# Pitch of the moving blocks of merged, h_a, y_b and u: 1280 bytes instead of 1344

## The chip, the core and the metric

One core of a Trainium2 chip runs the whole kernel as one program. The metric is the device time in microseconds (us) of one execution, median over runs. The engines of the core work side by side: TensorE (PE in the profile, its weight loads are PEld), VectorE (DVE), ScalarE (ACT), GpSimd (POOL) and the DMA queues, which SyncE (SP) feeds. TensorE's granted clock is one of two levels, 1.2 and 2.4 GHz; a value of 1.00 in the profile is 2.4 GHz. SBUF is the on-chip memory of 128 partitions in which all operands lie; a byte address below is an address within a partition, the same in every one.

## What is computed

One inference step of a decoder layer for 272 prompt tokens (16 of them internal meta tokens) and 64 sample tokens, 336 columns in all, of which 320 go on after the recurrent part. Cut to what matters here:

```python
xn = rmsnorm(x, g_mix);  z = xn @ w_in + b_in          # 2048 -> 11272 columns, split below
h, state = mlstm(q, k, v, ig, lf)                      # 4 heads of 256
h_a = sigmoid(zo) * h                                  # 1024 wide
y_b = zb * conv(zc * zu)                               # 1024 wide
merged = sigmoid(zga) * (h_a @ p_a) + sigmoid(zgb) * (y_b @ p_b)   # 2048 wide
x = x + merged @ w_o
u = relu(rmsnorm(x, g_ffn) @ w_up)                     # 2048 -> 8192
x = x + (u * u) @ w_down                               # 8192 -> 2048
```

## The kernel before

**Tiling.** Activations lie transposed: a tile such as `x_high` is [128 partitions, 16 blocks, T = 336 columns of fp32r]. Block k holds features 128k to 128k+127, a column is a token. Every large product is made in three parts to keep fp32 accuracy: weights and activations are each split into a high and a low half, and the product is high*high + high*low + low*high. Weights come in units of 512 KB (4 blocks of 128 rows by 256 columns) into a ring of four slots `raw`; ACT makes the high half (`w_high`, line 645), DVE the low half (`w_low`, line 1003), and PE multiplies.

**One unit on PE.** `blocks` (it calls `product`, line 1541) runs, for each of two output blocks b and each of four blocks k: weights `w_high` with the high activations, the same weights with the low activations, then `w_low` with the high activations. That is a triplet of matmuls, each 128x128 by 320 moving columns (1280 bytes of each partition), accumulated in PSUM; 24 matmuls are a unit. `unit` waits only for `low_done`, that is for the weights of the unit.

**Stages that the change touches.** After the four heads there is `merge`, eight groups of four accumulations: two over `x_high`/`x_low` (the gates, four units each), one over `h_a_high`/`h_a_low` and one over `y_b_high`/`y_b_low` (two units each). Then comes the product with w_o, eight accumulations over `merged_high`/`merged_low` (32 units). The MLP runs four chunks; in each, `up` makes 2048 of the 8192 hidden features from `x_high`/`x_low` (32 units) and `down` takes them from `u_high`/`u_low` (32 units). Between them ACT and DVE write `u_high` and `u_low`, two blocks at a time (lines 935 and 1469); the same is done for `merged` at lines 900 and 1410 and for h_a and y_b at lines 875, 876 and 1379. The order on each engine is written out by hand, with semaphores; PSUM accumulators alternate, so an accumulation is emptied while the next one runs.

**Where the blocks lie.** T is 336 and TO is 320. The tiles `merged_high` (line 235) to `u_low` (line 247) are declared with T columns a block, a pitch of 1344 bytes, but only the first TO columns are written and read (`c0 = 0`). `x_high` and `x_low` have the same pitch, are used with all 336 columns by the key and value products, and by the stages named above from column T0 = 16 on, 64 bytes into each block. The allocator places tiles one behind the other at multiples of 32 bytes. In the program of before, `w_high` is at 32896, `w_low` at 49280, `x_high` at 87168, `x_low` at 108672, `merged_high` and `u_high` at 139136, `h_a_high` at 160640, `h_a_low` at 171392, `y_b_high` at 182144, `y_b_low` at 192896, `merged_low` at 203648 and `u_low` at 160640: each is 128 more than a multiple of 256. A weight block is 512 bytes, so each weight block starts at 128 in its 256 bytes too. A pitch of 1344 is 5 times 256 plus 64, so block k of u starts at 128, 192, 0, 64 (k = 0 to 3 of a unit) and so on in turn, counted modulo 256; a block of x read from column 16 starts at 192, 0, 64, 128.

Of the kernel before, what the change touches and what calls it, by code (L numbers as in the profile page):

```python
# [26 lines left out]
F32R = mybir.dt.float32r  # L27
ALU = mybir.AluOpType
ACT = mybir.ActivationFunctionType
P = 128  # L30
# [12 lines left out]
def build(nc, x_prompt, x_sample, state_C, state_n, state_m, state_conv, meta, g_mix, w_in, b_in,  # L43
# [7 lines left out]
    CW = w_conv.shape[2]  # L51
# [5 lines left out]
    T = TP + TS  # L57
    TO = T - T0
    KB = D // P
    assert DK == GC and DV == GC and H * DV == CW == H * GC and D % (P * UK) == 0  # L60
    assert T <= 512 and TP % P == NMETA and TS <= P and TAPS == 3
    MW = H * DV
# [57 lines left out]
    with ExitStack() as ctx:  # L120
# [3 lines left out]
        def tile(stack, name, shape, dt=F32):  # L124
            return stack.enter_context(nc.sbuf_tensor(name, shape, dt))
# [106 lines left out]
        heads.close()  # L232

        with ExitStack() as st:
            mgh = tile(st, "merged_high", [P, KB, T], F32R)
            hah = tile(st, "h_a_high", [P, MW // P, T], F32R)
            hal = tile(st, "h_a_low", [P, MW // P, T], F32R)
            ybh = tile(st, "y_b_high", [P, CW // P, T], F32R)
            ybl = tile(st, "y_b_low", [P, CW // P, T], F32R)
            with ExitStack() as early:  # L240
                clast = tile(early, "conv_last", [(TAPS - 1) * (1 + NB), CW])
            mgl = tile(st, "merged_low", [P, KB, T], F32R)
        sga, sgb = tmp[:, :, 0:TO], sqacc[:]
        hT = sqacc
        with ExitStack() as st:
            uh = tile(st, "u_high", [P, KB, T], F32R)
            ul = tile(st, "u_low", [P, KB, T], F32R)
            yo = tile(st, "y_out", [P, 3, D])
            ur = tile(st, "u_relu", [P, GB, TO])
            uq = tile(st, "u_squared", [P, GB, TO])  # L250
# [1704 lines left out]
```

## Time and profile before

| | us |
|---|---|
| median of 3 runs | 1842.74 (1842.59 to 1842.75) |
| profiled execution, span from first to last instruction | 1840.9 |
| PE busy | 1830.1 (12561 matmuls) |
| PEld busy | 1826.5 |
| DVE busy | 948.7 |
| ACT busy | 708.3 |
| POOL busy | 40.9 |
| all matmuls at line 1541 on the chain that ended last | 97% of the span |

The granted clock of TensorE is 0.999 over the span. The span leaves out what lies ahead of the first and behind the last instruction: the median is 1.84 us above the profiled span. A matmul's duration in the trace (about 310 ns) is from its start to its modelled end and overlaps the next one; what a matmul costs is the time from its start to the start of the next, about 146 ns for 320 columns. The timeline view prints starts rounded to 10 ns.

### The profile page before, as it was taken

What the parts mean: (1) busy time and instruction counts of PE and PEld (TensorE: products, weight loads), DVE (VectorE), ACT (ScalarE), POOL (GpSimd) and SP (SyncE); (2) the same over time, 40 slices, a digit from 0 to 9 for tenths busy, and PEclk for the clock granted to TensorE, in tenths of its full rate; (3) what the DMA queues carried; (4) which work ended last, traced back from release to release, by engine and by line L of the source; (5) the groups of instructions that cost most, each with busy time, mean ns of one, the idle gap of its engine ahead of it and who ended that gap; (6) DMA issues with size and microseconds to landing.
All of it is one profiled execution on the core that took longest, in us unless ns stands there. A gap on an engine that the chain in (4) does not pass through costs nothing.

```text
span 1840.9 us, 33605 instructions
## 1 busy us (share of the span) xinstructions
PE 1830.1 (99%) x12561; PEld 1826.5 (99%) x12561; DVE 948.7 (52%) x1078; ACT 708.3 (38%) x863; POOL 40.9 (2%) x87
## 2 busy tenths in 40 slices
PE   9999999999999999999999999999999999999998
PEld 8999999999999999999999999999999999999998
DVE  6665656565644444445565544454445544455543
ACT  6444454545433333333433333333223333333433
POOL 2001000000100000000000000000000000000000
PEclk9999999999999999999999999999999999999999
DMA  8555667685654554544454444444444544444442
GB/s 230 149 137 184 190 194 218 190 229 172 189 151 145 152 150 146 150 156 150 137 159 150 148 148 150 151 145 159 149 148 138 158 150 151 148 154 149 137 158 93
DMA packets 293652, 292.86 MB, mean 159 GB/s; under 512 B 10742, under 2 KB 291222, under 8 KB 293608
## 3 DMA queue, kind: packets, MB, share of 16 engines
q1 hardware_dynamic: 282260, 282.12, 50.6%
q10 hardware_dynamic: 11044, 9.81, 1.6%
q8 instruction: 29, 0.48, 0.1%
q0 software_dynamic: 304, 0.34, 0.1%
q14 instruction: 15, 0.12, 0.0%
HBM read 280.05 MB, written 12.17 MB: 159 GB/s over the span
## 4 chain that ended last, share of the span: by engine, by line
PE 99%; DMA 0%; SPq 0%; issue 0%; ACT 0%
PE ps L1541 97%; DMA x_tok<-in_x_prompt_dram 0%; PE ps L1879 0%; PE ps L1563 0%; PE ps L1696 0%; PE ps L1697 0%; PE ps L1766 0%; PE ps L1768 0%; SPq L414 0%; PE ps L1759 0%; SPq L416 0%; PE ps L1760 0%; PE ps L1762 0%; PE ps L1814 0%; PE ps L1747 0%
## 5 line engine op out<-in xcount | busy, mean ns | idle before, releaser
L1003 DVE TENSOR_TENSOR w_low<-raw,w_high 128x1024 fp32r<-128x1024 f32 x511 | 619.2, 1224 | 589.4 <-ACT w_high L645 586.3
L645 ACT ACTIVATE w_high<-raw 128x1024 fp32r<-128x1024 f32 x511 | 533.0, 1056 | 670.5 <-PE ps L1541 663.6
L1541 PE MATMUL ps<-x_low,w_high 128*128 128x320 f32 (+2 forms) x2432 | 753.9, 310 | 0.0
L1541 PE MATMUL ps<-x_high,w_low 128*128 128x320 f32 (+2 forms) x2432 | 751.5, 309 | 0.0
L1541 PE MATMUL ps<-x_high,w_high 128*128 128x320 f32 (+2 forms) x2432 | 750.9, 309 | 0.2 <-ACT w_high L677 0.2
L1541 PEld LDWEIGHTS ps<-x_high,w_high 128*128 128x128 f32 x2432 | 456.7, 188 | 1.0 <-issue 0.6
L1541 PEld LDWEIGHTS ps<-x_high,w_low 128*128 128x128 f32 x2432 | 457.5, 188 | 0.0
L1541 PEld LDWEIGHTS ps<-x_low,w_high 128*128 128x128 f32 x2432 | 456.5, 188 | 0.1
L1541 PE MATMUL ps<-u_low,w_high 128*128 128x320 f32 x1024 | 317.2, 310 | 0.0
L1541 PE MATMUL ps<-u_high,w_low 128*128 128x320 f32 x1024 | 315.8, 308 | 0.0
L1541 PE MATMUL ps<-u_high,w_high 128*128 128x320 f32 x1024 | 314.1, 307 | 0.0
L1541 PEld LDWEIGHTS ps<-u_high,w_low 128*128 128x128 f32 x1024 | 193.0, 189 | 0.0
L1541 PEld LDWEIGHTS ps<-u_high,w_high 128*128 128x128 f32 x1024 | 192.4, 188 | 0.0
L1541 PEld LDWEIGHTS ps<-u_low,w_high 128*128 128x128 f32 x1024 | 192.1, 188 | 0.0
L1541 PE MATMUL ps<-merged_low,w_high 128*128 128x320 f32 x256 | 79.3, 310 | 0.0
L1541 PE MATMUL ps<-merged_high,w_low 128*128 128x320 f32 x256 | 78.9, 308 | 0.0
L1541 PE MATMUL ps<-merged_high,w_high 128*128 128x320 f32 x256 | 78.5, 307 | 0.0
L935 ACT ACTIVATE u_high<-u_squared 128x640 f32 (+1 forms) x32 | 23.7, 740 | 140.2 <-DVE u_squared L1467 140.2
L1541 PEld LDWEIGHTS ps<-merged_high,w_low 128*128 128x128 f32 x256 | 48.3, 189 | 0.0
L1541 PEld LDWEIGHTS ps<-merged_high,w_high 128*128 128x128 f32 x256 | 48.1, 188 | 0.0
L1541 PEld LDWEIGHTS ps<-merged_low,w_high 128*128 128x128 f32 x256 | 48.0, 188 | 0.0
L1504 DVE TENSOR_TENSOR x_T<-ps,x_T 128x640 f32 (+1 forms) x31 | 25.6, 825 | 42.1 <-PE ps L1541 42.1
(317 smaller groups left out, 1151.7 us busy)
## 6 DMA issues: line engine op xcount, KB each, us to landing
raw<-in_w_in_dram SPq DMA_DIRECT2D x175, 512.0 KB, 3.8
raw<-in_w_up_dram SPq DMA_DIRECT2D x128, 512.0 KB, 3.9
raw<-in_w_down_dram SPq DMA_DIRECT2D x128, 512.0 KB, 3.4
raw<-in_w_o_dram SPq DMA_DIRECT2D x32, 512.0 KB, 3.5
C_state<-in_state_mlstm_C_dram SPq DMA_DIRECT2D x16, 512.0 KB, 6.7
raw<-in_state_mlstm_C_dram SPq DMA_DIRECT2D x16, 512.0 KB, 4.0
out_dram<-C_state ACTq DMA_DIRECT2D x8, 1024.0 KB, 7.6
raw<-in_p_a_dram SPq DMA_DIRECT2D x16, 512.0 KB, 4.3
```

The source lines that it names most:

```text
L645: a.activation(wh[:, s % RING], raw[:, s % RING], ACT.Copy).then_inc(high_done, 1)
L935: a.activation(uh[:, ds(GB * j, GB), 0:TO], uq[:], ACT.Copy).then_inc(s_uh, 1)
L1003: v.tensor_tensor(wl[:, s % RING], raw[:, s % RING], wh[:, s % RING].bitcast(F32), ALU.subtract).then_inc(low_done, 1)
L1504: v.tensor_tensor(x2, ACC[pair][:, :, 0:TO], x2, ALU.add).then_inc(evacuated, 1)
L1541: return pe.matmul(out, lhsT, rhs, start=start, stop=stop)
```

## The change

Seven tiles are declared with TO = 320 columns a block instead of T = 336. A block is then 1280 bytes long and the next block follows at once. No instruction is added, removed or moved, and the slices `[:, k, 0:TO]` of all readers and writers stay as they are. `conv_last` isn't changed itself, but it and all tiles declared behind a shortened one start earlier.

```diff
         with ExitStack() as st:
-            mgh = tile(st, "merged_high", [P, KB, T], F32R)
-            hah = tile(st, "h_a_high", [P, MW // P, T], F32R)
-            hal = tile(st, "h_a_low", [P, MW // P, T], F32R)
-            ybh = tile(st, "y_b_high", [P, CW // P, T], F32R)
-            ybl = tile(st, "y_b_low", [P, CW // P, T], F32R)
+            mgh = tile(st, "merged_high", [P, KB, TO], F32R)
+            hah = tile(st, "h_a_high", [P, MW // P, TO], F32R)
+            hal = tile(st, "h_a_low", [P, MW // P, TO], F32R)
+            ybh = tile(st, "y_b_high", [P, CW // P, TO], F32R)
+            ybl = tile(st, "y_b_low", [P, CW // P, TO], F32R)
             with ExitStack() as early:
                 clast = tile(early, "conv_last", [(TAPS - 1) * (1 + NB), CW])
-            mgl = tile(st, "merged_low", [P, KB, T], F32R)
+            mgl = tile(st, "merged_low", [P, KB, TO], F32R)
...
         with ExitStack() as st:
-            uh = tile(st, "u_high", [P, KB, T], F32R)
-            ul = tile(st, "u_low", [P, KB, T], F32R)
+            uh = tile(st, "u_high", [P, KB, TO], F32R)
+            ul = tile(st, "u_low", [P, KB, TO], F32R)
```

The shortened tiles are 20480 and 10240 bytes a partition instead of 21504 and 10752. All four sizes are multiples of 256, so every start above stays 128 more than a multiple of 256, and with a pitch of 1280 = 5 times 256 every block starts there.

## Rows read from the trace of the kernel before

**Rows 1.** The page: busy time of TensorE, and the last chain by line.

```profile
PE 1830.1 (99%) x12561; PEld 1826.5 (99%) x12561; DVE 948.7 (52%) x1078; ACT 708.3 (38%) x863; POOL 40.9 (2%) x87
PE 99%; DMA 0%; SPq 0%; issue 0%; ACT 0%
```

**Rows 2.** Waits of PE: waiting line, releaser, us in total, times, longest.

```profile
PE ps L1549 <- POOL ident L539: 1.6, 1, 1.6
...
PE ps L1541 <- ACT w_high L677: 0.2, 1, 0.2
```

**Rows 3.** Two stretches: length, busy us of PE, PEld, DVE, ACT, POOL, clock, DMA.

```profile
1153.24:1265.46 112.22, 112.22 (x771) 112.22 (x769) 56.71 (x54) 37.52 (x39) 0.00 (x0) 1.00 0.48 150
1265.46:1377.68 112.22, 112.22 (x771) 112.22 (x770) 47.41 (x42) 34.44 (x33) 0.00 (x0) 1.00 0.47 150
```

**Rows 4.** Groups by form: operand read, shape, count, busy us, mean ns, idle.

```profile
L1541 PE MATMUL ps<-u_high,w_high 128*128 128x320 f32 x1024 | 314.1, 307 | 0.0
...
L1541 PE MATMUL ps<-merged_high,w_high 128*128 128x320 f32 x256 | 78.5, 307 | 0.0
...
L1541 PE MATMUL ps<-h_a_high,w_high 128*128 128x320 f32 x128 | 39.3, 307 | 0.0
L1541 PE MATMUL ps<-y_b_high,w_high 128*128 128x320 f32 x128 | 39.3, 307 | 0.0
```

**Rows 5.** Timeline of PE: start us, duration us; first, one, last triplet of u.

```profile
1041.03 0.30 PE L1541 MATMUL ps<-u_high,w_high 128*128 128x320 f32 x1
...
1272.48 0.30 PE L1541 MATMUL ps<-u_high,w_high 128*128 128x320 f32 x1
...
1826.10 0.31 PE L1541 MATMUL ps<-u_high,w_high 128*128 128x320 f32 x1
```

**Rows 6.** Line 1541 by short windows, blocks of u: count, duration ns min/median/max, starts.

```profile
L1541 PE MATMUL ps<-u_high,w_high x1: 304/304/304, 1272.5 to 1272.5; 128*128 128x320 f32 x1
L1541 PE MATMUL ps<-u_low,w_high x1: 309/309/309, 1272.6 to 1272.6; 128*128 128x320 f32 x1
L1541 PE MATMUL ps<-u_high,w_low x1: 309/309/309, 1272.8 to 1272.8; 128*128 128x320 f32 x1
...
L1541 PE MATMUL ps<-u_high,w_high x1: 304/304/304, 1272.9 to 1272.9; 128*128 128x320 f32 x1
L1541 PE MATMUL ps<-u_low,w_high x1: 310/310/310, 1273.1 to 1273.1; 128*128 128x320 f32 x1
L1541 PE MATMUL ps<-u_high,w_low x1: 308/308/308, 1273.2 to 1273.2; 128*128 128x320 f32 x1
...
L1541 PE MATMUL ps<-u_high,w_high x1: 307/307/307, 1273.3 to 1273.3; 128*128 128x320 f32 x1
L1541 PE MATMUL ps<-u_low,w_high x1: 308/308/308, 1273.5 to 1273.5; 128*128 128x320 f32 x1
L1541 PE MATMUL ps<-u_high,w_low x1: 309/309/309, 1273.6 to 1273.6; 128*128 128x320 f32 x1
...
L1541 PE MATMUL ps<-u_high,w_high x1: 312/312/312, 1273.8 to 1273.8; 128*128 128x320 f32 x1
L1541 PE MATMUL ps<-u_low,w_high x1: 312/312/312, 1273.9 to 1273.9; 128*128 128x320 f32 x1
L1541 PE MATMUL ps<-u_high,w_low x1: 307/307/307, 1274.1 to 1274.1; 128*128 128x320 f32 x1
```

**Rows 7.** The same view of x_high with w_high, blocks k = 0, 1, 2, 3.

```profile
L1541 PE MATMUL ps<-x_high,w_high x1: 304/304/304, 1160.3 to 1160.3; 128*128 128x320 f32 x1
...
L1541 PE MATMUL ps<-x_high,w_high x1: 307/307/307, 1160.7 to 1160.7; 128*128 128x320 f32 x1
...
L1541 PE MATMUL ps<-x_high,w_high x1: 312/312/312, 1161.1 to 1161.1; 128*128 128x320 f32 x1
...
L1541 PE MATMUL ps<-x_high,w_high x1: 304/304/304, 1161.6 to 1161.6; 128*128 128x320 f32 x1
```

**Rows 8.** ACT's group at line 935, MLP stages: busy us, mean ns, idle, releaser.

```profile
L935 ACT ACTIVATE u_high<-u_squared 128x640 f32 x25 | 18.5, 740 | 109.8 <-DVE u_squared L1467 109.8
```

## Prediction

> **What bounds the kernel now.** I read the page first: TensorE is busy for 1830.1 of 1840.9 us, and 99% of the chain that ended last is on it [rows 1]. DVE and ACT stand at 52% and 38%. The list of PE's waits says whether the matmuls ever stop for anything: it has four lines, of which the longest is 1.6 us and the last is 0.2 us, all at the start of the kernel [rows 2]. So from then on the time is the number of matmuls times the spacing of their starts, and only a change of that spacing can move it. The table of stretches shows this for a stage over x (up, the first of the two rows) and one over u (down, the second): 112.22 us each, PE busy throughout, the clock at 1.00, that is 2.4 GHz [rows 3]. Each holds 768 matmuls (32 units of 24; the view counts those that overlap its ends as well), so a start follows the last after 112.22/768 = 146.1 ns, and a triplet takes 438.4 ns. At 2.4 GHz, 320 columns are 133.3 ns: some 13 ns of each matmul are something other than columns, and this is what a layout could change.
>
> **How many matmuls are touched.** The groups by form give 1024 matmuls of u_high with w_high, 256 of merged, 128 of h_a and 128 of y_b, all at a mean of 307 ns [rows 4]. Each stands for a triplet: 1536 triplets, 4608 of 12561 matmuls. The products over x aren't touched.
>
> **What the change does to their operands.** It leaves the instructions alone and moves the start of each moving block. Before, the blocks of a unit start at 128, 192, 0 and 64 bytes in their 256; after, all start at 128. So the question is whether the spacing depends on where a block starts, and what it is at 128.
>
> **Reading the blocks apart.** The trace does show a dependence. Single matmuls, taken from one unit of u that begins at 1272.48 [rows 5], have these durations, in order (high*high, low activations, low weights): block 0 304, 309, 309 ns, sum 922; block 1 304, 310, 308, sum 922; block 2 307, 308, 309, sum 924; block 3 312, 312, 307, sum 931 [rows 6]. The mean of the four is 924.75. A duration includes a pipeline that overlaps the next matmul, so differences matter, not the sums. Is it the block's number (that is, the weight slice beside it) or its start address? The stage over x answers: there the same four addresses fall on other numbers, since x is read from 64 bytes on. Its high*high matmuls take 304, 307, 312, 304 ns for blocks 0 to 3 [rows 7], which start at 192, 0, 64 and 128. Sorted by address both stages agree: 128 gives 304, 192 gives 304, 0 gives 307, 64 gives 312. Blocks 0 to 3 of the next unit start 5376 bytes on, 256 more than a multiple of 512, and show the same pattern, so only the place in 256 bytes counts.
>
> **Working out the gain.** The spacing itself, from the starts: over all 1024 triplets of u, from the one at 1041.03 to the one at 1826.10 [rows 5], sorted by block (256 starts of each, 255 for the last block), the timeline's starts give 434.3, 437.6, 436.5 and 445.0 ns a triplet, mean 438.4. These starts are rounded to 10 ns, and since the pattern repeats, the rounding doesn't average out fully. The starts that the trace holds in whole ns give 435.1, 437.4, 436.7 and 444.3, mean 438.4; I take these. The step from the mean to block 0, whose start all blocks then have, is 3.3 ns by these; 2.75 ns by the durations (924.75 - 922); 4.0 ns by the rounded starts. Sum: 1536 x 3.3 ns = 5.1 us, with bounds 4.2 and 6.1.
>
> What the trace of before doesn't show is two neighbouring triplets at the same address: there every triplet starts 64 bytes further on in its 256 than the last. The spacing from the third matmul of a triplet to the next triplet's first is in question. Nearest rows: within a triplet the second and third matmul are at the same address and change weights as well; at address 128 that spacing is 146.7 ns in the ns starts, and the boundary spacing is between 146.2 and 147.4 ns for all four addresses. So I take 146.7 ns, no change. The other change within a triplet at 128, first to second matmul, where the weights stay the same, takes 141.7 ns; if the boundary fell to this, each triplet would be 5.0 ns shorter again. The long side is the 149.2 ns of the same step at address 64, 2.5 ns more, or 3.8 us, which would leave a gain of 1.3 us.
>
> **The rest of the change.** The writers of the tiles put two blocks of 320 columns at a time; the blocks are now contiguous. ACT's takes 740 ns, with ACT idle 109.8 us in all ahead of it, waiting for DVE [rows 8]; DVE is busy 47.41 of 112.22 us in the down stage and 56.71 in the up stage [rows 3]. Whatever a contiguous write saves or costs is off the path: nothing at PE waits for it [rows 2]. For cover: a pair of blocks written at the end of up is read by the fourth unit of down, three units or 3 x 3.5 = 10.5 us later. Would the cover go, each of the 32 writes could cost at most its 0.74 us, 24 us in all; I take none. A weight split has to keep up with a unit of 3.48 instead of 3.51 us; at a share near one half on DVE it does. The order of waits, the queues and the DMAs are the same, and the kernel's last part, behind 1826.39, works on other tiles.
>
> So the profiled span goes from 1840.9 to 1835.8 us, and the time, which stands 1.84 us above it, from 1842.74 to **1837.6 us**.
>
> **A rule that speaks against it.** The spacing by address is what rows 6 and 7 show. The Trainium skill, "TensorE: Matmul & The Clock Gate", section "Wait — 56ns, not 53.3ns?", has a fixed floor instead: columns over 2.4 GHz plus about 2.5 ns, whatever the address. By that rule an estimate for 320 columns is 135.8 ns, and the change would bring nothing. The trace disagrees twice: 146.1 ns, and 8 ns between the shortest and the longest duration of one form. And "SBUF — State Buffer", section "Who interferes with whom", gives TensorE two independent read ports for moving operand and weights, by which the slower rival below couldn't happen; no row here shows the ports.
>
> **Rivals.**
> - *Nothing.* The spread between blocks is a phase shift in a pattern whose mean is set elsewhere (weight loads, for instance, with PEld busy for 1826.5 us [rows 1]): what block 3 loses, others catch up, and with all blocks alike the mean stays 438.4 ns. For it: the means over x and over u are equal to 0.01 us in 112.22 [rows 3]. Against it: both stages have the same four addresses, so they'd be equal in my case too. Time 1842.7.
> - *Faster by more.* The boundary spacing falls to 141.7 ns: 8.3 ns a triplet, 1536 x 8.3 = 12.7 us, 1830.0 us. For it: an address that stays the same may be what the short step is about. Against it: the step from second to third matmul has the same address too, and takes 146.7.
> - *Slower.* Moving blocks and weight blocks now always start at the same place of their 256 bytes, and reads of a triplet's end meet the load of the next weights on the same memory bank at each boundary. Price: each triplet like the slowest one seen, 444.3 - 438.4 = 5.9 ns, 9.1 us, 1851.8 us. It decides as soon as the boundary costs over 3.3 ns more than 146.7, for then the gain is eaten. Against it: block 0 of u stands at the same place as its weights and is the fastest of all, and block 3 of x likewise is at 304 [rows 6, 7].
>
> **How the numbers follow.** My case gets 0.68, with a range of its own from 1836.0 to 1841.4 (gain 6.7 to 1.3: the upper bound of the step with a little more, and the long side of the boundary). Faster by more 0.12, nothing 0.11, slower 0.09. To hold 8 in 10 the range takes in my case and the faster rival: 1829.8 to 1841.4. A measurement of this kernel can tell about 0.2%, 3.7 us, from no change, so the bound is 1839.05 us: of my case some 0.07 lies above it. Faster 0.61 + 0.12 = 0.73, same 0.11 + 0.07 = 0.18, slower 0.09.
>
> **What would show it.** In the profile after, a down stage should last 256 x 435.1 = 111.4 us instead of 112.2, the w_o stage the same, an up stage 112.2 still. All high*high matmuls of u should last 304 ns and none 312. If the blocks of u are alike but the stage lasts 112.2, it is the first rival; with 110.1 us the second; with over 112.2 the third. The prediction is wrong at its root if durations of u still differ from block to block, or if PE gets waits in the list that had none.

## The result, and the profile after

The changed kernel takes 1845.13 us (median of 19 runs, 1844.75 to 1845.83) against 1842.63 us of the kernel before in the same runs: a ratio of 1.0013, 95% interval 1.0007 to 1.0019. It is slower by 2.5 us, a little over a tenth of a per cent. I had forecast 1837.6 us, 5.1 us less, with a range up to 1841.4.

The page says where not to look. TensorE is busy for as many matmuls and has as few waits; DVE and ACT do as much as before (948.7 and 708.3 us there). The first line is the span, the others answer to [rows 1]:

```profile
span 1843.4 us, 33605 instructions
...
PE 1834.2 (100%) x12561; PEld 1830.6 (99%) x12561; DVE 948.9 (51%) x1078; ACT 708.5 (38%) x863; POOL 40.9 (2%) x87
```

The list of PE's waits has one line left, the first of [rows 2], at the very start, so nothing new stands in PE's way.

The table of stretches shows the place of the loss. The rows are the product with w_o over merged, then an up stage over x and a down stage over u, which answer to [rows 3] (columns as there; each stretch runs from the start of the stage's first matmul to that of the next stage's first):

```profile
816.01:928.65 112.64, 112.64 (x770) 112.64 (x769) 59.79 (x64) 44.48 (x54) 0.00 (x0) 1.00 0.47 149
...
1154.43:1266.65 112.22, 112.22 (x770) 112.22 (x769) 56.71 (x54) 37.52 (x39) 0.00 (x0) 1.00 0.48 150
1266.65:1379.29 112.64, 112.64 (x770) 112.64 (x769) 47.38 (x42) 34.44 (x33) 0.00 (x0) 1.00 0.47 149
```

The up stage stays at 112.22 us, 438.3 ns for each of its 256 triplets. The stages over merged and u went from 112.22 to 112.64 us, 440.0 ns a triplet. (Levels like these are worked out so in what follows: the length of a stage over its triplets, for h_a and y_b the mean from the first start to the last of each of the eight groups.) y_b and seven of h_a's eight groups are at 440.0 too (438.3 and 438.6 before). The sum is 1536 triplets x 1.67 ns = 2.6 us, all of the loss.

Within a triplet the blocks are now all alike. The view of line 1541 by short windows, blocks 0 and 3 of one unit of u, where [rows 6] had 304, 309, 309 and 312, 312, 307 ns:

```profile
L1541 PE MATMUL ps<-u_high,w_high x1: 309/309/309, 1273.7 to 1273.7; 128*128 128x320 f32 x1
L1541 PE MATMUL ps<-u_low,w_high x1: 309/309/309, 1273.8 to 1273.8; 128*128 128x320 f32 x1
L1541 PE MATMUL ps<-u_high,w_low x1: 309/309/309, 1274.0 to 1274.0; 128*128 128x320 f32 x1
...
L1541 PE MATMUL ps<-u_high,w_high x1: 309/309/309, 1275.0 to 1275.0; 128*128 128x320 f32 x1
```

So block 3 got faster, as forecast, but block 0 got slower though its address didn't change: its first matmul takes 309 ns where it took 304, at the same place of the same tile. That can't be if a place has a price of its own. By the starts in whole ns, the step from the first matmul of a triplet to the second, 141.7 ns before at this place, is 147.0 on average over u now; the other two, 146.7 before, are 146.7 and 146.3.

### The profile page after: what moved, and what is told of

It reads as the page before. It is cut to its first block, busy times and chain, and to the rows that moved or that the text cites. A ratio compares the mean times of both kernels' runs of the same rounds, so it can differ in the third digit from the quotient of the medians.

```text
span 1843.4 us, 33605 instructions
## 1 busy us (share of the span) xinstructions
PE 1834.2 (100%) x12561; PEld 1830.6 (99%) x12561; DVE 948.9 (51%) x1078; ACT 708.5 (38%) x863; POOL 40.9 (2%) x87
## 4 chain that ended last, share of the span: by engine, by line
PE 99%; DMA 0%; SPq 0%; ACT 0%; issue 0%
PE ps L1541 98%; PE ps L1563 0%; PE ps L1879 0%; PE ps L1697 0%; PE ps L1696 0%; PE ps L1766 0%; DMA x_tok<-in_meta_tokens_dram 0%; PE ps L1768 0%; PE ps L1759 0%; PE ps L1760 0%; PE ps L1762 0%; PE ps L1747 0%; PE ps L1814 0%; PE ps L1918 0%; ACT y_out L984 0%; SPq L414 0%
```

## The experiments

"Place" means a block's start address counted modulo 256. All kernels but two (the old pitch with pads, and one part alone, which start from the kernel before) are the changed kernel with other paddings or pitches. "64 on" and "64 back" say that the low half of a tile starts 64 bytes above or below its high half, counted so; a stage's level is its mean time for a triplet. Each stage is read by itself, so one kernel tries several layouts, with the reservation that a stage can also be moved by what ran ahead of it, as is seen below. The line of `product` moves down by the number of added lines.

**Moving whole tiles.**

```diff
+            tile(st, "pad_mh", [P, 32])
             mgh = tile(st, "merged_high", [P, KB, TO], F32R)
+            tile(st, "pad_hh", [P, 48])
...
+            tile(st, "pad_yh", [P, 56])
...
+            tile(st, "pad_ml", [P, 24])
...
+            tile(st, "pad_uh", [P, 48])
             uh = tile(st, "u_high", [P, KB, TO], F32R)
```

> The changed kernel, pitch 1280, with pads that move whole tiles: in their 256 bytes all blocks of u start at 64, of merged at 0, of h_a at 192, of y_b at 160 (in the changed kernel all at 128). Theory A, neighbours: the spacing depends on how a block's place in its 256 bytes differs from that of the block read just before; equal places give 146.7 ns wherever they are. Expected: 146.7 ns (440.0 a triplet) in all four stages, 1845.1 us. Rival B, own place, as my prediction had it: each place has its own price. Expected: u 444.3 ns a triplet, merged 436.7, h_a 437.4, so 1024 x 4.3 = 4.4 us more in u and 1.2 us less elsewhere, about 1848.3 us.

Measured: 1846.67 us. All four stages at 440.0 ns a triplet, u at place 64 included, as theory A said. Rival B, the theory of my prediction, wanted 444.3 there and falls. But the time is 1.6 us above theory A's, and the stretches show that the rest is in stages that weren't touched (up and down, the second chunk):

```profile
1154.77:1267.40 112.63, 112.63 (x770) 112.63 (x769) 56.70 (x54) 37.62 (x39) 0.00 (x0) 1.00 0.48 149
1267.40:1380.04 112.64, 112.64 (x771) 112.64 (x770) 47.37 (x42) 34.51 (x33) 0.00 (x0) 1.00 0.47 149
```

The up stage went from 112.22 to 112.63 us, though x, its weights and its code are where they were. Neither theory had room for that.

**Gaps between blocks.**

```diff
-            hah = tile(st, "h_a_high", [P, MW // P, TO], F32R)
-            hal = tile(st, "h_a_low", [P, MW // P, TO], F32R)
+            hah = tile(st, "h_a_high", [P, MW // P, 384], F32R)
+            hal = tile(st, "h_a_low", [P, MW // P, 384], F32R)
...
-            uh = tile(st, "u_high", [P, KB, TO], F32R)
-            ul = tile(st, "u_low", [P, KB, TO], F32R)
+            uh = tile(st, "u_high", [P, KB, 384], F32R)
+            ul = tile(st, "u_low", [P, KB, 384], F32R)
```

> The changed kernel with a pitch of 1536 bytes for u and h_a: each block still starts at 128 in its 256 bytes, but no longer where the last one ended. merged and y_b stay at 1280. Theory A, neighbours by place in 256 bytes: no difference, 440.0 ns a triplet in u and h_a, 1845.1 us. Rival C, run-on: the loss comes from blocks that follow one another without a gap. Expected then: u and h_a back at 438.4 ns or less a triplet, 1152 x 1.6 = 1.9 us less, 1843.2 us or below.

Measured: 1845.07 us, all four stages at 440.0 ns. Contiguity is not the cause; that all blocks have one place is enough.

**Low halves moved.**

```diff
+            tile(st, "pad_hl", [P, 48])
             hal = tile(st, "h_a_low", [P, MW // P, TO], F32R)
+            tile(st, "pad_yh", [P, 16])
             ybh = tile(st, "y_b_high", [P, CW // P, TO], F32R)
+            tile(st, "pad_yl", [P, 8])
             ybl = tile(st, "y_b_low", [P, CW // P, TO], F32R)
...
+            tile(st, "pad_ml", [P, 24])
             mgl = tile(st, "merged_low", [P, KB, TO], F32R)
...
+            tile(st, "pad_ul", [P, 16])
             ul = tile(st, "u_low", [P, KB, TO], F32R)
```

> The changed kernel, pitch 1280, with the low half of each tile moved against its high half: u_low starts at 192 (64 on), merged_low at 0 (128 on), h_a_low at 64 (64 back), y_b_low at 160 (32 on), the high halves all at 128. A triplet now reads high, low, high, so its place goes out and back, and the next triplet starts at the same place as the last matmul. Theory A: the spacing of the steps that change place differs from 146.7 ns; a step on and the step back needn't cancel, so each of the four stages gets a spacing of its own, other than 440.0 ns a triplet in at least two of them. Rival B, own place: high*high and low weights as at 128, the matmul with the low half as at its own place, so u 148.3 instead of 146.7 there. Rival E: the change of place counts only between triplets (with new weights slices): 440.0 ns in all four stages, 1845.1 us.

Measured: 1838.56 us, ratio to the kernel before 0.9979 (0.9967 to 0.9990). u (64 on) is at 433.3 ns, h_a (64 back) and y_b (32 on) at 433.1, merged (128 on) at 440.0. Here is the down stage of the second chunk, and behind it the up stage:

```profile
1264.78:1375.71 110.93, 110.93 (x771) 110.93 (x769) 47.36 (x42) 34.50 (x33) 0.00 (x0) 1.00 0.48 151
1375.71:1488.35 112.64, 112.64 (x771) 112.64 (x769) 56.70 (x54) 37.62 (x39) 0.00 (x0) 1.00 0.48 149
```

A change of place from one matmul to the next can shorten the rhythm: at distances of 32 and 64 it did here, at 128 it didn't. Rival E, for which only steps between triplets count, falls. Again the untouched up stage went to 112.64.

**Other pitches.**

```diff
-            mgh = tile(st, "merged_high", [P, KB, TO], F32R)
-            hah = tile(st, "h_a_high", [P, MW // P, TO], F32R)
+            mgh = tile(st, "merged_high", [P, KB, 328], F32R)
+            hah = tile(st, "h_a_high", [P, MW // P, 368], F32R)
...
-            uh = tile(st, "u_high", [P, KB, TO], F32R)
+            uh = tile(st, "u_high", [P, KB, 352], F32R)
```

(the low halves likewise)

> The changed kernel with other pitches: u 1408 bytes (each block 128 further on in its 256), merged 1312 (32 on), h_a 1472 (192 on, that is 64 back), y_b stays at 1280. Theory A: each step size has its own mean: in the kernel before a step of 64 gave 438.4 ns a triplet, a step of 0 gives 440.0. So u, merged and h_a differ from 440.0 and possibly from 438.4, y_b stays at 440.0. Rival B, own place: the mean over the places visited. u visits 128 and 0: 435.9 ns, 1024 x 4.1 = 4.2 us less; h_a visits all four, 438.4 ns; the time about 1840.6 us. Rival E as to the size: any step at all gives 438.4 ns.

Measured: 1844.79 us. merged 441.2 ns (that is 112.96 us), h_a 442.4 in seven of its eight groups, y_b 439.8. So in these stages steps of 32 on and of 64 back between blocks are worse than none, and rival B's 1840.6 us is far off. Theory A is borne out by merged and h_a only: it wanted u away from 440.0 as well. The reading that matters is u, whose four down stages come from one function and read the same addresses (in the program the first and the last stand apart, the second and third are one loop); the first two (with the up stage between them):

```profile
1042.25:1154.03 111.78, 111.78 (x770) 111.78 (x769) 47.37 (x42) 34.51 (x33) 0.00 (x0) 1.00 0.47 150
1154.03:1266.25 112.22, 112.22 (x770) 112.22 (x769) 56.70 (x54) 37.53 (x39) 0.00 (x0) 1.00 0.48 150
1266.25:1378.89 112.64, 112.64 (x770) 112.64 (x769) 47.38 (x42) 34.42 (x33) 0.00 (x0) 1.00 0.47 149
```

The first takes 111.78 us, 436.7 ns a triplet, the second 112.64, 440.0 (and so do the third and fourth). Same matmuls, same addresses, same clock, two levels, and each holds for its whole stage. The level is therefore not a function of these addresses alone. That something is carried in from what ran ahead is the likeliest reading; no run changes that and nothing else. This was to be seen in the kernel before, too, had I looked. The first line is the up stage of its first chunk, behind a break: two of its units run earlier, and its next matmul is left out, so that 719 spacings remain. The second chunk's up stage is the first of [rows 3]. The other two lines are the high*high matmuls of both stages (count, duration ns min/median/max, starts):

```profile
935.58:1041.03 105.45, 105.45 (x722) 105.45 (x720) 57.82 (x58) 36.19 (x38) 0.00 (x0) 1.00 0.50 155
...
L1541 PE MATMUL ps<-x_high,w_high x239: 307/308/309, 935.9 to 1040.6; 128*128 128x320 f32 x120
...
L1541 PE MATMUL ps<-x_high,w_high x256: 304/307/312, 1153.2 to 1265.0; 128*128 128x320 f32 x128
```

105.45/719 = 146.7 ns against 112.22/768 = 146.1 ns, on the same x. And the durations of 304 and 312 ns, from which I read a price for each place, don't occur in the first stage, though its blocks stand at the same four places: block 3, at 128, takes 308 ns there and 304 in the second.

**All halves 64 on, x too.**

```diff
+        tile(ctx, "pad_xl", [P, 16])
         xl = tile(ctx, "x_low", [P, KB, T], F32R)
+        tile(ctx, "pad_x_end", [P, 48])
...
+            tile(st, "pad_hl", [P, 16])
             hal = tile(st, "h_a_low", [P, MW // P, TO], F32R)
...
+            tile(st, "pad_ul", [P, 16])
             ul = tile(st, "u_low", [P, KB, TO], F32R)
```

(y_b_low and merged_low likewise 64 on)

> The changed kernel (pitch 1280) with the low half of every moving tile 64 bytes further on in its 256 than the high half: u, merged, h_a, y_b, and x_low too, whose pitch stays 1344. Theory A as it now stands (steps between matmuls that change the place are shorter, u and h_a and y_b took 433.3 ns a triplet in the run with moved halves): 433.3 ns in u, merged, h_a and y_b, that is 1536 x 6.7 = 10.2 us less than the changed kernel, about 1835 us if x stays at 439 to 440; and if the pads work at the pitch of 1344 too, x at about 433 to 434, 2432 x 5.3 = 13 us less again, 1822 us. Rival H: with a pitch of 1344 the pads do nothing or harm, since its blocks change place already: x at 438.8 or above.

Measured: 1850.65 us, the slowest of all. Theory A misses; rival H is right about x, which is at 440.0 in the up stages, but it says nothing of what happened to the others. (x is read with other widths too: a run of 192 matmuls with 322 columns is at 448.1 ns a triplet instead of 444.9, runs of 144 with 336 columns at 459.9 instead of 463.2.) u, merged, h_a and y_b are at 442.0 to 442.2, where u with the same distance had 433.3. The down stage of the second chunk:

```profile
1270.06:1383.26 113.20, 113.20 (x770) 113.20 (x769) 47.38 (x42) 34.48 (x33) 0.00 (x0) 1.00 0.46 148
```

**Other distances.** As the last, with pads of 192 bytes ahead of `x_low` and `u_low`, 96 ahead of `h_a_low`, and such that merged_low is 96 back and y_b_low 32 back.

> The changed kernel (pitch 1280) with other distances of low from high halves in their 256 bytes: u 64 back, merged 96 back, h_a 96 on, y_b 32 back, x_low 64 back. Theory A: all that isn't 0 or 128 (which gave 440.0) gives 433.3 ns a triplet in u, h_a, y_b and merged: about 1835 us, x aside. Rival J, direction: only some distances gain, so that at least one of the four stays at 440.0. For x: 64 back and the pitch's 64 on may cancel, then x is above 440.

Measured: 1840.53 us. u (64 back) 433.5, y_b (32 back) 438.1, merged (96 back) 440.0, h_a (96 on) 440.7, x 440.0. Rival J is right: distances of 96 gain nothing here, as 128 didn't in the run with moved halves. But x_low was moved as well, which by the last run can spoil other stages: that 96, or 32 back, would do no better with x_low in its old place wasn't tried.

**The old pitch with pads.**

```diff
-            uh = tile(st, "u_high", [P, KB, TO], F32R)
-            ul = tile(st, "u_low", [P, KB, TO], F32R)
+            uh = tile(st, "u_high", [P, KB, T], F32R)
+            tile(st, "pad_ul", [P, 16])
+            ul = tile(st, "u_low", [P, KB, T], F32R)
```

(merged, h_a and y_b in the same way, `x_low` behind a pad of 32 bytes)

> The kernel before (pitch 1344) with low halves moved in their 256 bytes: u 64 on, merged 32 on, h_a 128 on, y_b 64 back, x_low 32 on. Theory A: the pads gain at either pitch, since the steps within a triplet don't depend on the pitch: u, merged, y_b at about 433 ns, h_a at 438 to 440. Rival H: the pitch of 1344 has its own best of 438.4 and the pads add nothing: all four at 438 to 440 ns, 1842 to 1845 us.

Measured: 1843.25 us. u 440.0, merged 438.3, y_b 439.7, h_a 437.7 (128 on). Rival H holds in the main, the best being 0.9 ns (h_a, from 438.6): in this kernel, in which x_low lies elsewhere too, no pad gives much, and 64 on, which gains 6.7 ns in u at 1280, costs 1.6 at 1344. The two changes of place can't be added up.

**Moving the low weights.**

```diff
+        tile(ctx, "pad_wl", [P, 16])
         wl = tile(ctx, "w_low", [P, RING, UK, GC], F32R)
+        tile(ctx, "pad_w_end", [P, 48])
```

(and pads that put h_a_low 64 on, y_b_low 64 back)

> The changed kernel with w_low 64 bytes further on in its 256 (at 192, w_high at 128), u and merged with both halves at 128, h_a_low 64 on, y_b_low 64 back. Theory F: what counts is the place of the moving block against the weights that are loaded at the same time; then moving the weights does what moving the low half did, and u and merged leave 440.0 ns a triplet by 2 ns or more, in either direction. Theory G: only the moving blocks count among themselves: u and merged at 440.0, h_a and y_b at 433.3 as in the run with moved halves.

Measured: 1843.72 us. u and merged at 440.0, h_a at 433.9, y_b at 433.2. Theory G, for these stages: moving the low weights changes how the three steps divide a triplet (u's matmuls have mean durations of 310, 308 and 309 ns instead of 309 each) but not the level. The place of the weights against the moving blocks, on which my slower rival was built, isn't the cause of the loss in u and merged: for w_low this run shows it, for w_high the one with whole tiles moved, in which the blocks left the weights' place. It isn't without effect elsewhere: in this run the first up stage fell from 440.0 to 438.3 ns (behind its break), and the 192 matmuls with 322 columns rose from 444.9 to 448.4, with x at its old places modulo 256.

**The best layout, and whether it is its addresses.** The first has pads of 64 bytes ahead of the four low halves, the second the same with 256 bytes more ahead of `merged_high` and `u_high`, the third has the low halves 64 back.

```diff
             uh = tile(st, "u_high", [P, KB, TO], F32R)
+            tile(st, "pad_ul", [P, 16])
             ul = tile(st, "u_low", [P, KB, TO], F32R)
```

> The changed kernel (pitch 1280), x_high and x_low where they were in the kernel before, and the low half of u, merged, h_a and y_b 64 bytes further on in its 256 than the high half. It is the best layout seen so far (u, h_a, y_b at 433.3 ns a triplet) with merged in it too. Expected by what the run with moved halves showed: 433.3 ns in all four, 1536 x 5.0 = 7.7 us less than the kernel before, and x in the stages beside them at 440.0 instead of 438.3 (1216 triplets, 2.0 us more): 1837.0 us. Theory K, carried rhythm: the spacing also depends on the state in which a stage is entered. If the level of u in the run with x_low moved (442.3) came from x's rhythm, u is at 433.3 here. Rival L, places in more than 256 bytes: see the next kernel.

> The kernel with four low halves 64 on, all its tiles from merged_high and u_high on 256 bytes further up, at exactly the addresses that they had in the run with all halves 64 on (u_high 139392, u_low 159936), where u took 442.3 ns a triplet; x_low where it was before. Theory K, carried rhythm: u at 433.3, merged, h_a and y_b at 433.3 as well, 1837 us, for the cause of 442.3 was the way in which x was read ahead of it. Rival L, place in 512 bytes or more: u, merged, h_a and y_b at 442.2 again, 1845 us or more.

> As the kernel with four low halves 64 on, but 64 back (at 64, high halves at 128). h_a, u and y_b took 433.1 to 433.3 ns with this distance in three different runs. Expected: 433.3 ns in all four stages, 1837.0 us, the same as with 64 on. Theory K would allow one of the stages another level, since each is entered from x.

Measured: 1837.00 us (ratio to the kernel before 0.9968, interval 0.9956 to 0.9980), 1837.06 us (0.9954 to 0.9983) and 1837.02 us (0.9969, interval 0.9956 to 0.9981). In all three the four stages are at 433.1 to 433.3 ns and the up stages behind a down stage at 440.0, as expected. With 64 on, the product over merged, then an up and a down stage:

```profile
815.10:926.03 110.93, 110.93 (x771) 110.93 (x769) 59.80 (x64) 44.45 (x54) 0.00 (x0) 1.00 0.48 152
...
1150.14:1262.78 112.64, 112.64 (x770) 112.64 (x769) 56.67 (x54) 37.57 (x39) 0.00 (x0) 1.00 0.48 149
1262.78:1373.71 110.93, 110.93 (x770) 110.93 (x769) 47.39 (x42) 34.47 (x33) 0.00 (x0) 1.00 0.47 151
```

And its matmuls of u, all 1024 of each kind (count, duration ns min/median/max, starts), which show the new rhythm, short, long, middle:

```profile
L1545 PE MATMUL ps<-u_high,w_high x1024: 302/303/303, 1039.2 to 1820.4; 128*128 128x320 f32 x171
L1545 PE MATMUL ps<-u_low,w_high x1024: 311/311/311, 1039.3 to 1820.6; 128*128 128x320 f32 x171
L1545 PE MATMUL ps<-u_high,w_low x1024: 307/307/310, 1039.5 to 1820.7; 128*128 128x320 f32 x171
```

The second kernel has u at the very addresses at which it took 442.2 ns when x_low was padded; here it takes 433.3, as its down stage of the second chunk shows:

```profile
1262.79:1373.72 110.93, 110.93 (x770) 110.93 (x769) 47.34 (x42) 34.47 (x33) 0.00 (x0) 1.00 0.48 151
```

So rival L falls. Of the moving tiles only x_low lies elsewhere (besides it, small tiles behind x_low lay 256 bytes further on there). That it was x's rhythm, carried into u, agrees with theory K, but what carries it wasn't seen. It isn't the level of x, which is 440.0 in the up stages of both kernels; only the way in which the steps divide it differs (the longest step of its four blocks is 156 ns with x_low padded, 149 without).

**One part alone.**

```diff
-            uh = tile(st, "u_high", [P, KB, T], F32R)
-            ul = tile(st, "u_low", [P, KB, T], F32R)
+            uh = tile(st, "u_high", [P, KB, TO], F32R)
+            ul = tile(st, "u_low", [P, KB, TO], F32R)
```

> One part of the change alone: only u_high and u_low at a pitch of 1280, merged, h_a and y_b at 1344 as before. If the loss is the step from 438.3 to 440.0 ns in each triplet at pitch 1280: u 440.0, the others 438.3, 1024 x 1.67 = 1.7 us more than the kernel before, 1844.3 us. If the loss had another cause (the writers, the place of tiles): no such split by stage.

Measured: 1844.35 us, ratio 1.0008 (0.9998 to 1.0017), which by itself can't be told from no change. The trace can tell it: product over merged, up stage, down stage:

```profile
815.12:927.34 112.22, 112.22 (x771) 112.22 (x769) 59.80 (x64) 44.49 (x54) 0.00 (x0) 1.00 0.48 150
...
1153.12:1265.34 112.22, 112.22 (x771) 112.22 (x769) 56.69 (x54) 37.52 (x39) 0.00 (x0) 1.00 0.48 150
1265.34:1377.98 112.64, 112.64 (x771) 112.64 (x769) 47.38 (x42) 34.44 (x33) 0.00 (x0) 1.00 0.47 149
```

Only the stage whose pitch changed is longer. The span is 1842.0 us, 1.1 above the 1840.9 of the kernel before; the four down stages account for 1.7, and up to the product over merged the run was 0.5 us ahead.

## Why the prediction was wrong

- *What bounds the kernel, and how much of it is touched.* Right: no wait of PE came or went, DVE and ACT didn't matter, the writers of the tiles cost nothing, and all of the loss lies in the 1536 triplets, at one spacing each.
- *Reading the blocks apart.* The durations were read correctly, but "only the place in 256 bytes counts" is false in the kernel before already: its first up stage has the same four places and other durations (307 to 309 ns, not 304 to 312). What I took from it was the step that failed: that a block's spacing is a property of its start, so that every block would get that of block 0, "whose start all blocks then have". In both stages over which I compared, a place was always reached from the place 64 below it, so the place and the step that led to it couldn't be told apart. The kernel with whole tiles moved tells them apart: place 64, 192, 160 or 0, always 440.0.
- *Working out the gain.* The term of 3.3 ns a triplet (438.4 to 435.1) was 1.67 ns in the other direction. (Its upper bound, 438.4 - 434.3, is 4.1 rather than 4.0 ns, which decides nothing.) Of the three spacings at place 128 I had questioned only the boundary between triplets, and that one did stay near 146.7 ns (146.3). The one I took over unquestioned, first to second matmul at 141.7 ns, rose to 147.0: 435.1 + 5.3 - 0.4 = 440.0, the measured level. Why it was short in the kernel before isn't shown. A step of 64 lay ahead of it, but one lay ahead of all four blocks, whose first spacings were 141.7, 141.7, 144.3 and 149.3 ns: the short one belongs to the pattern of four, not to one step. All my bounds stood around the boundary and none around this, so the range missed.
- *The rivals.* "Nothing" came nearest, and its reasoning was the right half: the differences between blocks are how a rhythm is divided up, and its length is another matter. It missed by 2.4 us because the length changes too when the steps vanish. "Faster by more" was wrong at this layout, and yet its argument with the sign turned round fits the moved halves: there the short step, 140.0 ns, comes with a change of place, from the high to the low half. "Slower" has the right sign by the wrong mechanism: blocks moved away from the weights' place, and weights moved away from the blocks', both stay at 440.0 in u and merged.
- *The rule against the change.* A fixed floor would have had no change. The measured 1.3 per mille are small beside my 2.8 the other way, but the floor isn't fixed: 320 columns with a weight load each took 433.1 to 442.4 ns a triplet here, 144.4 to 147.5 ns a matmul, by layout and by what ran ahead.
- *What would show it.* I had written that over 112.2 us in a down stage means slower; it is 112.64. I had also written that all high*high matmuls of u should last 304 ns; none of 312 is left, but they last 309. Durations of u don't differ from block to block, so my sign of an error at the root stayed silent although the error was there.

What stays open: why a pitch of 1344 gives 438.3 ns where equal places give 440.0, by what mechanism a change of place shortens the rhythm, why distances of 32 on and of 64 do at pitch 1280 and those of 96 and 128 didn't, and what, if anything, is carried from one stage into the next.

## What to carry to other kernels

A spacing that is read at one position of a repeating pattern belongs to the pattern, not to the position: before pricing a layout by its best block, ask whether the block keeps its time in another stage with the same addresses, and which neighbours made it fast, and bound every term that the neighbours could move. Where a kernel is nothing but back-to-back matmuls, a few bytes of padding between the two halves of an operand are worth trying, for they cost only their bytes: here 64 bytes between high and low halves, with a pitch that is a multiple of 256, took 0.3% off the kernel before and 0.4% off the changed one. Try it on the whole kernel, since stages that weren't touched can change their level with it, and in a kernel with the same pad at another pitch, or on x_low too, u was slower.

## What wasn't expected of the hardware

- With a new weight load for each matmul of 320 fp32r columns at 2.4 GHz, the mean spacing settles at a level and stays there for a whole stage of 768 matmuls. Most often it was 433.3, 438.3 or 440.0 ns a triplet; 433.5, 436.7, 441.2 and 442.2 were seen too. Whenever all moving blocks, high and low, started at one place in 256 bytes it was 440.0: at five places (0, 64, 128, 160, 192), and with the blocks close together or 256 bytes apart.
- The level isn't fixed by the addresses: u at a pitch of 1408 took 436.7 ns in its first down stage and 440.0 in the other three, and x in the up stages goes from 438.3 to 440.0 when other tiles are moved and it isn't.
- A tile that isn't touched can therefore pay for one that is: of the 7.7 us that the four padded tiles gained over the kernel before, x gave back 2.0.
